# One decoder step in a single kernel: the sample scores are weighed in eight small tiles, and the waits around them and at the end are placed anew

### What is the reference?

```python
def indexer_topk(qi, wi, ki, q_pos, topk):
    s = jnp.einsum('bthd,bsd->bths', qi, ki) * (IDX_DIM ** -0.5)
    score = jnp.einsum('bths,bth->bts', jax.nn.relu(s), wi * (IDX_HEADS ** -0.5))
    score = jnp.where(adm, score, -jnp.inf)
    _, idx = lax.top_k(score, topk)          # then the rows of cache_k and cache_v at idx
...
x = x + mix_out(attention, conv, ...)        # w_in, w_pa, w_pb, w_o
x = x + square(relu(rmsnorm(x) @ w_mlp_in)) @ w_mlp_out
y = rmsnorm(x, norm_final_g)
```

### What was edited?

`combine` takes eight products of 64 rows, 32 columns and 256 elements for a page in place of two of 128 rows, 64 columns and 512 elements; the scores come out in two banks, and eight copies of 32x256 take them to `scw` in place of three larger ones. The product for the new keys goes behind the last `combine`. ScalarE in place of VectorE copies the first two pages' keys, and it copies `Wc` and pair 3 ahead of two high parts. `picked` waits in the second half of pair 14 (PICK is 1), and the bias work behind it moves by half a pair. VectorE takes the low part of unit 124 ahead of the gathered units, and the weighing of the new keys is parted in two; the gathers wait for low parts four units later. In the last pair, each of the two output tiles is added, turned, squared and multiplied by itself, and the last scaling and stores are cut anew. The diff, cut to its core:

```diff
@@ -65,7 +65,8 @@
 RAW = 3
-PICK = 0
+PICK = 1
+Y_PIECES = ((0, 512), (512, 1024), (1024, D))
 XT_PIECES = ((0, 2), (2, 4), (4, 8), (8, 12), (12, 16))
...
@@ -471,14 +467,16 @@
                             pe.wait_ge(done, t * 2 + (n0 + i // 2 - 1))
-                        product3(i, t * 4 + (base - C_MIX + i + 1), 2 * (i // 2), rhs, CK * (i % 2), i % 2 == 0, i % 2 == 1)
+                        if last and t == 3 and i == 3:
+                            last_product(base - C_MIX + 16, rhs)
+                        else:
+                            product3(i, t * 4 + (base - C_MIX + i + 1), 2 * (i // 2), rhs, CK * (i % 2), i % 2 == 0, i % 2 == 1)
                         if last and i % 2 == 0 and 2 * t + i // 2:
                         turn(t, False)
-                    turn_y(7)
                 else:
@@ -495,6 +493,31 @@
                 m.then_inc(S["y_turned"], 1)
+
+            def last_product(split, rhs):
+
+                pe.wait_ge(S["wl_ready"], split)
+                rh, rl_ = rhs
+                for o in range(2):
+                    out = bank(2 + o, 0, TOK)
+                    for k in range(CK):
+                        wh, wl = (w[:, 1, k, o * P:o * P + P] for w in (WH, WL))
+                        pe.matmul(out, wh, rh[:, CK + k, :], start=False, stop=False)
+                        pe.matmul(out, wh, rl_[:, CK + k, :], start=False, stop=False)
+                        m = pe.matmul(out, wl, rh[:, CK + k, :], start=False, stop=(k == CK - 1))
+                        if o == 1 and k == 4:
+                            turn_half(0)
+                    m.then_inc(S["chunk_used"], 1)
+                turn_half(1)
+
+            def turn_half(e):
+
+                pe.wait_ge(S["res_add"], 8 * (DFF // D) + 8 + e)
+                if e == 0:
+                    pe.wait_ge(S["y_copied"], 6)
+                for q in range(2):
+                    transpose(bank(6, 2 * P * q + P * e, P), xT[:, KT - 2 + e, q * P:q * P + P])
+                transpose(bank(7, P * e, P, NS), xT[:, KT - 2 + e, SEQ:TOK]).then_inc(S["y_turned"], 1)
 
@@ -613,8 +636,15 @@
                 pe.wait_ge(S["sscore_relu"], 2 * b + 2)
-                for c in range(2):
-                    m = pe.matmul(PM[ID * c:ID * c + ID, 2 + c, :], Wc[:, b, :], rl[:, b % 2, c, :], start=(b == 0), stop=(b == DB - 1))
+                if b == 0:
+                    pe.wait_ge(S["snew_relu"], 1)
+                for x in range(2):
+                    r = slice(ID * x, ID * x + ID)
+                    for c in range(2):
+                        for half in range(2):
+                            g = NS * (2 * c + half)
+                            m = pe.matmul(PM[g:g + NS, 2 + x, 0:256], Wc[r, b, NS * x:NS * x + NS], rl[r, b % 2, c, 256 * half:256 * half + 256],
+                                          start=(b == 0), stop=(b == DB - 1))
                 m.then_inc(S["scomb_done"], 1)
@@ -635,18 +665,18 @@
                     for i in range(DB):
-                        m = pe.matmul(bank(3, DT * i, DT, ID), qs2[0:ID, i].rearrange("p h t -> p (h t)"),
+                        m = pe.matmul(bank(3, 256 + DT * i, DT, ID), qs2[0:ID, i].rearrange("p h t -> p (h t)"),
                                       kiT[0:ID, SEQ + DT * i:SEQ + DT * i + DT], start=True, stop=True)
                         ask(b)
+                else:
+                    combine(DB - 1)
                     pe.wait_ge(S["snew_relu"], 1)
                     for i in range(DB):
-                        m = pe.matmul(bank(3, ID, DT, NS), Wc[0:ID, i, 0:NS], rln[:, DT * i:DT * i + DT], start=(i == 0), stop=(i == DB - 1))
+                        m = pe.matmul(bank(4, 0, DT, NS), Wc[0:ID, i, 0:NS], rln[:, DT * i:DT * i + DT], start=(i == 0), stop=(i == DB - 1))
                     m.then_inc(S["snew_done"], 1)
-                else:
-                    combine(DB - 1)
                     pe.wait_ge(S["consts_in"], 16)
@@ -657,7 +687,7 @@
             bias_table()
-            pe.wait_ge(S["scomb_added"], 4)
+            pe.wait_ge(S["scomb_added"], 9)
             pairs(5, 8)
@@ -696,10 +726,12 @@
             oneb_turn(0)
+            win_half(KP + 1, 0)
             oneb_turn(1)
-            win_half(KP + 1, 0)
             oneb_turn(2)
+            win_half(KP + 1, 1)
             oneb_turn(3)
+
             def bias_at(j):
@@ -713,7 +745,7 @@
 
-            win_half(KP + 1, 1, bias_at)
+            win_half(KP + 2, 0, bias_at)
 
...
@@ -971,18 +1002,28 @@
                 prompt_relu(h)
-            highs(3 * UNIT + 11)
             act.wait_ge(S["wc_turned"], 1)
             act.wait_ge(S["win_evac"], RAW)
-            evac(3, qi[3])
+            act.wait_ge(S["chunk_used"], UNIT * 3 + UNIT)
+            copy(qi[3], PM[:, 2:4, 0:TOK]).then_inc(S["win_evac"], 1)
+            highs(3 * UNIT + 12)
+
+            def first_keys(b):
+
+                for c in range(2):
+                    act.wait_ge(S["kp_turned"], 2 * b + c + 1)
+                    copy(kiP[:, b, :].rearrange("x (p j) -> x p j", j=8)[:, :, 4 * c:4 * c + 4],
+                         bank(6 + c).rearrange("x (j p) -> x p j", j=4)).then_inc(S["kp_copied"], 1)
 
 
+            first_keys(0)
             for h in range(12, IH):
                 prompt_relu(h)
+            first_keys(1)
             for at in range(2 * DB):
@@ -993,9 +1034,11 @@
                     act.wait_ge(S["snew_done"], 1)
-                    act.activation(rln, bank(3, 0, NS, ID), ACT.Relu).then_inc(S["snew_relu"], 1)
+                    act.activation(rln, bank(3, 256, NS, ID), ACT.Relu).then_inc(S["snew_relu"], 1)
             act.wait_ge(S["scomb_done"], DB)
-            copy(sc2[:, 0:512], bank(2, rows=2 * NS)).then_inc(S["scomb_added"], 1)
+            for x in range(2):
+                for half in range(2):
+                    copy(sc2[NS * x:NS * x + NS, 256 * half:256 * half + 256], bank(2 + x, 0, 256, NS, NS * half)).then_inc(S["scomb_added"], 1)
 
...
@@ -1387,14 +1442,15 @@
             dve.wait_ge(S["scomb_done"], DB)
-            for i in range(2):
-                dve.tensor_copy(scw[NS * (1 - i):NS * (1 - i) + NS, 512:1024],
-                                PM[ID + NS * i:ID + NS * i + NS, 3, :]).then_inc(S["scomb_added"], 1)
+            for x in range(2):
+                for half in range(2):
+                    dve.tensor_copy(scw[NS * (1 - x):NS * (1 - x) + NS, 512 + 256 * half:768 + 256 * half],
+                                    bank(2 + x, 0, 256, NS, ID + NS * half)).then_inc(S["scomb_added"], 1)
             snew, srow = small[0:NS, 0:DT], small[0:NS, 8:8 + DT]
             step(dve.tensor_scalar(srow, const("ok4", NS), -1.0, -NEG, ALU.add, ALU.mult))
-            dve.tensor_tensor(snew, bank(3, ID, DT, NS), const("ok4", NS), ALU.mult).then_inc(S["scomb_added"], 1)
-            dve.wait_ge(S["scomb_added"], 4)
+            dve.tensor_tensor(snew, bank(4, 0, DT, NS), const("ok4", NS), ALU.mult).then_inc(S["scomb_added"], 1)
+            dve.wait_ge(S["scomb_added"], 9)
             step(dve.tensor_tensor(snew, snew, srow, ALU.add))
@@ -1448,6 +1504,7 @@
             dve.tensor_copy(offs[:], row).then_inc(S["rows_ready"], 1)
+            lows(UNIT * KP + 5)
             step(dve.tensor_scalar(dist[:], pw, -1.0, const("tpos")[:, 0:1], ALU.mult, ALU.add))
@@ -1461,9 +1518,11 @@
 
-            def weigh(rows, out):
+            def by_query(rows):
                 by2 = rows.rearrange("p (a b) -> p a b", a=2)
                 step(dve.tensor_tensor(by2, by2, PM[:, 6:8, :], ALU.mult))
+
+            def by_head(rows, out):
                 dve.tensor_reduce(out, rows.rearrange("p (h d) -> p h d", h=H), AX_X, ALU.add).then_inc(S["unit_read"], 1)
@@ -1483,20 +1542,24 @@
                 dve.wait_ge(ks[n % RK], 16 * (n // RK + 1))
-                weigh(kv[:, n % RK, :], lg[:, n, :])
+                by_query(kv[:, n % RK, :])
+                by_head(kv[:, n % RK, :], lg[:, n, :])
                 lows(unit_end(n) + 4)
                     one_hot(n - 1)
-                elif n == 8:
+                elif n == 10:
                     dve.wait_ge(S["spread_done"], 3)
                     dve.wait_ge(S["kn_in"], 16 * DT)
-                    weigh(knrep[:], qstep_k[:])
+                    by_query(knrep[:])
+                    lows(unit_end(n) + 5)
+                elif n == NEWKEY + 6:
+                    by_head(knrep[:], qstep_k[:])
                     dve.wait_ge(S["unit_read"], n + 2)
-                    lows(unit_end(n) + 6)
+                    lows(unit_end(n) + 5)
                     step(dve.scalar_tensor_tensor(out=rnew, in0=qstep_k[:], scalar=QKS, in1=rnew, op0=ALU.mult, op1=ALU.add))
@@ -1722,11 +1785,27 @@
             step(dve.memset(small[:, 0:64], 1.0))
-            for w in range(8):
-                residual_pair(C_MLP + 32 * (DFF // D) - 16, w // 2, w % 2, w < 7, w - 1 if w else None)
-            dve.wait_ge(S["y_squared"], 8)
```

(98 more changed lines are left out.)

### What did one profiled run look like?

How to read it: one execution, slowest core, us unless ns; L and a number is a source line. 1 busy time by engine, 2 the same in 40 slices (tenths; PEclk the granted TensorE clock), 3 DMA queues, 4 the chain that set the end, 5 groups by cost and what they waited for, 6 DMA issues and landing times.

```text
span 1761.3 us, 32319 instructions
## 1 busy us (share of the span) xinstructions
PE 1724.8 (98%) x13612; PEld 1683.4 (96%) x13612; DVE 1059.2 (60%) x1177; ACT 681.6 (39%) x837; POOL 537.3 (31%) x430
## 2 busy tenths in 40 slices
PE   9999989999989999999999999999999999999996
PEld 9869989999989999999999999999999999999996
DVE  6969988799987432455446544455444554445443
ACT  6544434534445555333333333333323333333332
POOL 1637768798967668100330000000000000000000
PEclk9999999999999999999999999999999999999998
DMA  8625548998979974644454444444444444444442
GB/s 315 204 79 176 182 136 301 337 344 307 323 267 333 328 249 155 221 167 167 167 190 152 163 164 167 167 167 167 161 160 161 165 165 167 167 168 162 155 161 102
DMA packets 74671, 351.85 MB, mean 200 GB/s; under 512 B 8962, under 2 KB 11138, under 8 KB 53540
## 3 DMA queue, kind: packets, MB, share of 16 engines
q1 hardware_dynamic: 50256, 269.25, 44.6%
q0 software_dynamic: 19584, 71.31, 11.5%
q10 hardware_dynamic: 4724, 9.75, 1.6%
HBM read 343.84 MB, written 6.44 MB: 199 GB/s over the span
## 4 chain that ended last, share of the span: by engine, by line
PE 78%; DVE 18%; issue 1%; ACT 1%; DMA 1%; POOL 0%; ACTq 0%; POOLq 0%; DVEq 0%
PE PM L452 20%; PE PM L454 19%; PE PM L453 19%; PE PM L432 5%; PE PM L433 5%; PE PM L434 5%; DVE lg L1467 3%; DVE kv L1466 3%; DVE ix L1408 2%; DVE scw L1410 2%; DVE scw L1407 2%; DVE VL L1231 2%; PE PM L807 2%; PE PM L414 1%; DVE mask L1339 1%
## 5 line engine op out<-in xcount | busy, mean ns | idle before, releaser
L874 ACT ACTIVATE WH<-wring 128x2048 fp32r<-128x2048 f32 (+1 forms) x163 | 307.3, 1885 | 679.9 <-PE PM L454 676.1
L1630 DVE TENSOR_TENSOR WL<-wring,WH 128x2048 fp32r<-128x2048 f32 x159 | 364.6, 2293 | 341.0 <-ACT WH L874 341.0
L1763 POOL TENSOR_TENSOR VL<-wring,VH 128x512 fp32r<-128x512 f32 x273 | 357.7, 1319 | 172.2 <-ACT VH L874 167.6
L432 PE MATMUL PM<-hH,VH 128*128 128x288 f32 x1312 | 397.6, 303 | 7.6 <-DVE VL L1231 5.1
L433 PE MATMUL PM<-hL,VH 128*128 128x288 f32 x1312 | 387.9, 296 | 0.0
L434 PE MATMUL PM<-hH,VL 128*128 128x288 f32 x1312 | 386.5, 295 | 0.0
L452 PE MATMUL PM<-XH,WH 128*128 128x288 f32 x1280 | 379.1, 296 | 1.5 <-DVE WL L1637 1.5
L452 PE MATMUL PM<-YH,WH 128*128 128x288 f32 x1280 | 379.4, 296 | 0.0
L453 PE MATMUL PM<-YL,WH 128*128 128x288 f32 x1280 | 377.6, 295 | 0.0
L453 PE MATMUL PM<-XL,WH 128*128 128x288 f32 x1280 | 377.6, 295 | 0.0
L454 PE MATMUL PM<-XH,WL 128*128 128x288 f32 x1280 | 376.3, 294 | 0.0
(11 more groups left out here) (279 smaller groups left out, 1695.1 us busy)
## 6 DMA issues: line engine op xcount, KB each, us to landing
wring<-w_in SPq DMA_DIRECT2D x176, 512.0 KB
wring<-w_mlp_in SPq DMA_DIRECT2D x64, 1024.0 KB
wring<-w_mlp_out SPq DMA_DIRECT2D x64, 1024.0 KB
wring<-w_o SPq DMA_DIRECT2D x16, 1024.0 KB
wring<-w_pb SPq DMA_DIRECT2D x8, 1024.0 KB
wring<-w_pa SPq DMA_DIRECT2D x8, 1024.0 KB
xT<-x_t SPq DMA_DIRECT2D x1, 2304.0 KB, 9.9
kv<-x_prompt SPq DMA_DIRECT2D x2, 1024.0 KB, 7.7
```

The source lines that it names most:

```text
L432: pe.matmul(out, vh, th[:, k, :], start=(k == 0), stop=False)
L874: return act.activation(out, in_, ACT.Copy, **kw)
L1630: dve.tensor_tensor(WL[:, i % 2], wring[:, i % 2], WH[:, i % 2], ALU.subtract).then_inc(S["wl_ready"], 1)
L1763: pool.tensor_tensor(VL[:, u % 4], r, VH[:, u % 4], ALU.subtract).then_inc(S["vl_pool"], 1)
```

### How fast was the old version?

| | before |
|---|---|
| median of 3 runs | 1764.42 us |
| profiled execution, its own time | 1763.2 us |
| its span | 1761.3 us |
| TensorE busy | 1724.8 us (98%) |
| VectorE busy | 1059.2 us (60%) |
| ScalarE busy | 681.6 us (39%) |
| GpSimd busy | 537.3 us (31%) |
| mean granted clock | 0.995 |
| granted clock from 250 to 260 us | 0.76 |
| GpSimd's last scaling, 32x1024 (L1812) | 3.76 us |

### What did the forecast say?

TensorE, busy 98% of the span, was taken to bound the kernel. Gains of 5 us (top-k earlier), 4.5 us (picked rows and low part, after waits returning) and 1.5 us (tail) sum to 11 us: 1753.5 us, range 1747 to 1761.

### Did it help?

Faster: a run takes 0.6% less time than it did.

The kernel after takes 1753.05 us (median of four runs, 1752.22 to 1754.93) beside 1764.66 us before (median of four, 1764.03 to 1765.42). The measured ratio is 0.994 with a 95% interval of 0.9927 to 0.9952; the quotient of the two medians is 0.9934, and further down, too, the ratios with an interval differ by up to 0.001 from the quotient of the medians. The profiled execution took 1752.91 us for a span of 1751.1 us, 10.2 us under the span before.

A forecast was written before the change was run, and what follows sets the result against it.

The forecast's parts named there:

- Eight small tiles run side by side: Weighing of the sample scores: sixteen records take an estimated 0.6 us a page, about 0.45 us less for each of eight pages, 3.6 us.
- the smaller copies: Ahead of the top-k: the smaller copies give back about 0.5 us.
- The named way to slower: Weighing: small tiles run at most two at a time, adding 8.6 us over eight pages; kernel near 1769 us; chance of slower 0.07.
- Keys and weights copied earlier on ScalarE: Turning of the keys: waits of 1.11 us behind the weights' copy and 1.40 us behind VectorE's key copy shrink by about 2 us.
- The top-k starts about 5 us earlier: End of the sample-score stage: the top-k, and all behind it, starts 5 us earlier.
- The move of the picked rows: Pair 14: moving 48 matmuls (about 6.4 us) half a pair covers the 5.1 us comb wait and some 2.5 us of slow stretch.
- The early low part of unit 124: Behind the picked rows: making it early takes away most of TensorE's 2.4 us wait on VectorE.
- About half of some 10 us comes back as waits before pair 30: Gathered keys: gathers start when comb comes, key maximum already holds TensorE 1.4 us; about half returns as waits, leaving 4.5 us.
- The tail gives about 1.5 us: Kernel's end: last residual add (0.76 us), six transposes (0.87 us), squares and GpSimd's scaling shrink by about half, about 1.5 us.

### Why the prediction held, and which of its steps did not

The main cause of the faster kernel is that TensorE waits less and works less ahead of the gathered keys. Three runs put a part back each. With the picked rows waiting in the first half of pair 14 again the kernel took 1759.59 us in place of 1753.05 us (6.5 us); with the old two-tile weighing 1755.58 us (2.5 us); with the first keys copied by VectorE again 1754.93 us (1.9 us). The tail is 0.9 us shorter in the trace. Together this is 11.8 us, and the kernel gained 11.6 us. The first of the three lies clear of the scatter of the runs; the runs of the other two, four each, reach into the range of the kernel after, and these two rest on their traces as well, whose spans are 1.8 and 2.2 us longer. No run put the tail back.

- *Eight small tiles run side by side, about 0.45 us less for each of eight pages.* Right: a page's weighing went from 1.08 to 0.66 us and the pages came 0.41 us closer together. Eight pages at 0.45 us less 0.5 us for the smaller copies were counted as 3.1 us, and putting the weighing and its copies back cost 2.5 us. "TensorEngine Tiling (Array Packing)" of the Trainium skill, section Tiling Modes, says that the array splits into eight independent tiles of 64 rows by 32 columns; the trace agrees, since sixteen records with a median of 388 ns each took 0.66 us together. The named way to slower, no more than two tiles at a time at 2.16 us a page, did not come about.
- *Keys and weights copied earlier on ScalarE save about 2 us.* Right in size: 1.9 us with VectorE copying the first keys again, and the wait for the weights went from 1.11 to 0.78 us. The keys had a third wait, of 0.75 us, which I had not counted.
- *The top-k starts about 5 us earlier.* Nearly: its first search moved from 120.42 to 116.16 us, 4.3 us. The stage itself gave some 5.3 us, but TensorE comes to it 0.9 us later than before; it does so by 0.8 to 1.2 us in the four kernels made from the kernel after, too, and why is open.
- *The move of the picked rows covers the 5.1 us wait and some 2.5 us of slow clock.* Right: pair 14 ended 7.8 us earlier beyond what the score stage had given. But the move by itself, with the kernel before around it, was worth only 3.3 us, since TensorE then waited 3.65 us in pair 15 for a low part that GpSimd made behind its wait for the row offsets. With four of GpSimd's low parts put ahead of that wait, and nothing else, it was 3.3 us again, and TensorE waited 5.57 us for the low part of unit 124 on VectorE.
- *The early low part of unit 124 takes away most of the 2.4 us wait on VectorE.* Wrong. That wait stood at 402 us, behind the new keys, and the kernel after still has it, 2.36 us at 411.8 us. I had put a wait to a unit by its engine and line without looking when it happened. What the early low part does, as far as the traces show, is to keep the 5.57 us wait from arising: it runs at 254.29 us, ahead of the first gathered unit at 260.37 us.
- *About half of some 10 us comes back as waits before pair 30, since the gathers start when comb comes and the maximum over the keys already holds TensorE.* The size came out near (7.8 us gained, 3.2 us lost again, 4.6 us kept, where 4.5 us was counted), but the mechanism is wrong. In the trace of the kernel with the picked rows early again all pairs from 14 to 29 were 8.0 to 8.7 us later than in the kernel after, so the lead was not eaten by the chain of keys; the wait for the maximum was 1.1 us with the picked rows early and late (1.4 us before the change), and the maximum itself moved by 8.3 us. The chain follows TensorE: VectorE waited 15.7 us in it for high parts and 3.7 us for gathered rows. The 3.2 us were lost with early picked rows, too (3.5 us). They went mainly into two stretches of matmuls at the slower level, which the trace before did not have behind its waits there: 12 matmuls behind a wait of 2.19 us on GpSimd at 268.7 us and 14 behind the wait of 2.36 us on VectorE at 411.8 us, 0.24 us apart in place of 0.133 us, about 1.3 and 1.5 us by this estimate. The second wait stayed with another part of the change, the parting of the new keys' weighing: with this weighing whole again it was gone, pair 29 came 12.67 us ahead of before in place of 9.02 us, and the kernel took 1751.68 us. The gain of 1.4 us lies within the scatter of four runs. By the median, putting the picked rows back cost 6.5 us, more than the 4.5 us counted. Two terms that were mis-sized, the 2.4 us that did not go and the half that the chain did not take back, cancelled in the sum; that the total came out near is in part luck.
- *The tail gives about 1.5 us.* It gave 0.9 us, 1.2 us behind the last add less some 0.3 us for three transposes that moved ahead of it: the last add went from 0.76 to 0.45 us, the transposes from 0.87 us for six to 0.55 us for three, GpSimd's scaling from 3.76 to 2.37 us.

What stays open is how much of the late picked rows' gain the half-pair move of the bias work carries, which no run tried by itself, and whether the lead is kept in full in every run: with the picked rows early, the traced run took 1.7 us more than the median of its kernel. With the new keys whole the traced run took 2.3 us less than the median, so the trace's 3.65 us and the medians' 1.4 us agree only in their direction.

### What carries over to other kernels?

When a wait is taken away by moving the waiting engine's work later, look at the program order of the engines that feed it: here each low part that stood behind the same late result became the next wait (3.65 us, then 5.57 us), and the gain stayed only in the kernel where the low parts of both engines had moved ahead. Before a wait is put to a cause, ask when it happened; a total by line mixes several. And whether a chain eats a gain is seen in its own waits: a chain that waits for the engine that was sped up can be expected to follow.

### What did the runs show of the hardware?

A tiny VectorE operation lasted as long as GpSimd's work beside it. In the kernel after, the last step of the new keys (8 elements a partition, two inputs in SBUF) took 2.27 us and ended at 406.12 us; GpSimd's two subtractions ended at 406.09 us:

```profile
403.85 2.27 DVE L1563 SCALAR_TENSOR_TENSOR lg<-qstep_k,lg 128x8 f32<-128x8 f32 x1
```

```profile
403.54 2.55 POOL L1840 TENSOR_TENSOR VL<-wring,VH 128x512 fp32r<-128x512 f32 x2
```

Before the change it took 1.02 us and ended at 396.41 us, where two subtractions of GpSimd ended at 396.37 us. With the new keys' weighing in one piece it took 0.17 us, at 382.98 us, between two of GpSimd's subtractions (one ended at 382.70 us, the next began at 383.85 us). "SBUF — State Buffer" of the Trainium skill, section Who interferes with whom, says that a VectorE instruction with two SBUF inputs contends with a GpSimd instruction that reads SBUF, for a shared port pair that is an exclusive lock. The trace agrees that the step waits for GpSimd; here it lasted through two of its instructions.

Waits of nearly the same length had different ends. Before, TensorE stood still for 2.37 us at 402 us, the matmuls behind it were 0.13 us apart, and the granted clock of 400 to 420 us was 1.00. After, it stood still for 2.36 us at 411.8 us and matmuls went from 0.13 us apart to 0.24 us apart behind it, at 1.2 in place of 2.4 GHz, with a granted clock of 0.91 in the same window. With the picked rows early again, with the picked rows late alone, and with GpSimd's low parts moved as well, the wait was 2.36 or 2.37 us, and 11 to 14 matmuls behind it were 0.24 us apart. So a wait of 2.4 us cost its own length in one trace and an estimated 1.2 to 1.5 us more in four (11 to 14 matmuls, 0.107 us each).
